# The router's input in an encoder layer's mixing stage: h turned on VectorE after a trip through DRAM, in place of transposes on TensorE

## The chip, the cores and the metric

The kernel runs on one core of a Trainium2 chip, in float32. The metric is the time of one execution on the device, in microseconds (us). TensorE multiplies matrices, VectorE, ScalarE and GpSimd (POOL in the profile) do the elementwise work, and SyncE (SP) issues most of the DMAs. Each engine works through its own instructions in order, and engines wait for one another by semaphores.

## The reference

One encoder layer over 2048 and 1024 tokens of 1024 features. Two mixers (a state-space scan and a diagonal recurrence) give 512 columns each; the second is gated. A projection, a residual and a layer norm follow, then a router with 16 experts, two of them for each token, and a second norm. What matters here is the middle:

```python
y_s5 = y * sigmoid(y @ w_glu + b_glu)                      # the gate, 512 columns
mix = concatenate([y_ssd, y_s5], axis=-1) @ w_out[i]
x = layer_norm(ALPHA * x + g1 * mix, ln1_g[i], ln1_b[i])
h = x * (1.0 + sc2) + sh2
probs = softmax(h @ w_router + b_router)                   # the router's logits: this change
f = moe(h, probs, ...)                                     # reads h and the chosen experts' weights
x = layer_norm(ALPHA * x + g2 * f, ln2_g[i], ln2_b[i])
```

## The kernel before

The program runs stage after stage: projections, the two mixers, the mixing stage (`mix_out`), the choice of experts (`route`), the experts with the last norm. A stage ends with the semaphores' clearing, so the next starts when all engines have ended it. The change touches `mix_out` alone, and the host's layout of `w_router`.

`mix_out` goes over the 3072 tokens in 6 blocks of 512 rows (`NWIDE`, index `m`), each of 4 tiles of 128 rows (`TPW`, index `a`; `n` counts the 24 tiles). For a block, SyncE loads the two mixers' outputs by quadrant: four loads put a quarter of the columns each on 32 partitions (`load_y`, into `yb` and `ya`), so that VectorE's transposes of 32x32 squares give the columns on the partitions (`turn_y`, L1604 and L1607). SyncE also loads the block's rows of x (`load_x`, L1539).

TensorE, in the order that `in_order` writes out for it and for ScalarE: for a block the gate's products (`turn_gate`, L1680, 32 of the profile's matmuls), then for each tile the products with `wo` (`products`, L1689, 32 matmuls in three pieces). Between the pieces lie the logits of the tile two before (`logits`, L1709, then `summed`, L1714, which adds up the four partial sums in `part`), and at a tile's end the transposes of h of the tile before (`turn_h`, L1701, 8 of them into two PSUM banks). The first tile's products also wait for the router's weights (`wr_here`).

ScalarE makes the sigmoids of the gate (L1740, into `sg`), scales w_out once at the start (L1783), and per tile: copies out the partial logits (L1766) and their sum (L1773), scales v for the last norm (L1752), stores v and h to DRAM (L1755 and L1758), and moves the transposed h out of PSUM into `ht` (L1762).

VectorE multiplies sigmoid and y (L1616, four per block), turns the next block's y, and normalizes per tile: two products with g1 that free the banks (L1630, L1631), the residual (L1633), the statistics (L1636, L1639), then, when GpSimd has the root, L1641, L1642 and L1643. Its steps are counted in the semaphore `ln`. GpSimd makes the root (L1583, L1585) and then h from v in two instructions (L1592, L1595), 24 times. Two buffers each serve v, h and the product's banks.

Of the kernel before, what the change touches and what calls it, by code (L numbers as in the profile page):

```python
# [16 lines left out]
ALU = mybir.AluOpType  # L17
ACT = mybir.ActivationFunctionType
AX = mybir.AxisListType

P = 128
D = 1024
SAMPLE, PROMPT = 2048, 1024
TOK = SAMPLE + PROMPT
KT = D // P
WIDE = 512
NWIDE = TOK // WIDE
WIDE_SAMPLE = SAMPLE // WIDE
TPW = WIDE // P
NT = TOK // P  # L30
# [21 lines left out]
NE, NG, EPG, DE = 16, 4, 4, 512  # L52
STREAMS, BLK = 2, 64
SQ = 32
QUADS = P // SQ
# [1443 lines left out]
def mix_out(nc, C, S, y_ssd, yg, x, mod, W, v_dram, h_dram):  # L1499


    TURNS = NWIDE // 2
    KY = SSD // P
    WR = 32
    YG = WIDE // SQ
    with ExitStack() as ctx:
        sb = lambda n, s: ctx.enter_context(nc.sbuf_tensor("mix_" + n, s, F32))
        wg, wo, wr = sb("wg", [P, KY, SSD]), sb("wo", [P, KT, D]), sb("wr", [P, KT, WR])
        norm_w, b_glu = sb("norm_w", [P, KY]), sb("b_glu", [P, KY])
# [3 lines left out]
        xt = sb("xt", [P, 2, TPW, D])  # L1513
        yt, gt, sg = sb("yt", [P, 2, KT, WIDE]), sb("gt", [P, KY, WIDE]), sb("sg", [P, KY, WIDE])
        v, h, ht = sb("v", [P, 2, D]), sb("h", [P, 2, D]), sb("ht", [P, KT, P])
        kept_v = sb("kept_v", [P, 2, D])
        stats, mean = sb("stats", [P, 2, 6]), sb("mean", [P, 2, 2])
        flat = lambda a: a.rearrange("p a n -> p (a n)")
        gate_here, wg_here, wo_here, wr_here, scale_here, norm_here, ya_here, yb_here, one_added, y_turned, wo_ready, glu_mm, taken, gated, mixed, mix_read, ln, rooted, h_made = (
            S(n) for n in ("gate_here", "wg_here", "wo_here", "wr_here", "scale_here", "norm_here", "ya_here", "yb_here", "one_added", "y_turned", "wo_ready", "glu_mm", "taken", "gated", "mixed", "mix_read", "ln", "rooted", "h_made"))  # L1520
        h_turned, h_taken, routed, kept, v_scaled = (S(n) for n in ("h_turned", "h_taken", "routed", "kept", "v_scaled"))
        x_here, v_stored, h_stored = ([S(f"{n}{j}") for j in range(2)] for n in ("x_here", "v_stored", "h_stored"))
# [4 lines left out]
        with nc.Block() as block:  # L1527
            @block.sync
            def _(sp):
                def load_y(m):  # L1530
                    wide = bass.ds(m * WIDE, WIDE) if not isinstance(m, int) else slice(m * WIDE, (m + 1) * WIDE)
                    for to, of, here in ((yb, yg, yb_here), (ya, y_ssd, ya_here)):
                        for b in range(QUADS):
                            own = slice(b * SSD // QUADS, (b + 1) * SSD // QUADS)
                            sp.dma_start(to[b * SQ:(b + 1) * SQ], of[wide, own].rearrange("(g q) n -> q g n", q=SQ)).then_inc(here, 16)

                def load_x(m, j):
                    wide = bass.ds(m * WIDE, WIDE) if not isinstance(m, int) else slice(m * WIDE, (m + 1) * WIDE)
                    sp.dma_start(xt[:, j], x[wide, :].rearrange("(a p) n -> p a n", p=P)).then_inc(x_here[j], 16)  # L1539

                load_y(0)
                sp.dma_start(wo[:].rearrange("p k n -> p (k n)"), W["w_out"]).then_inc(wo_here, 16)
                load_x(0, 0)
                for s in range(2):
                    for kind, to, here in ((4, scale, scale_here), (2, g1, norm_here), (3, shift, norm_here)):
                        sp.dma_start(to[:, s, :], mod[s:s + 1, kind * D:(kind + 1) * D].to_broadcast([P, D])).then_inc(here, 16)
                sp.dma_start(ln_g[:], W["ln1_g"].to_broadcast([P, D])).then_inc(norm_here, 16)
                sp.dma_start(ln_b[:], W["ln1_b"].to_broadcast([P, D])).then_inc(norm_here, 16)
                sp.wait_ge(wr_cleared, 1)
                sp.dma_start(wr[:, :, 0:NE], W["w_router"].rearrange("(k p) n -> p k n", p=P)).then_inc(wr_here, 16)  # L1550
                sp.wait_ge(y_turned, 2)
                load_y(1)
                load_x(1, 1)
                with sp.Fori(1, TURNS) as t:
                    for j in range(2):
                        m = t * 2 + j
                        sp.wait_ge(y_turned, m * 2)
                        sp.nop(nofuse=True)
                        load_y(m)
                        sp.wait_ge(ln, (m - 1) * TPW * LN)  # L1560
                        sp.nop(nofuse=True)
                        load_x(m, j)

            @block.gpsimd
            def _(pool):
# [9 lines left out]
                with pool.Fori(0, TURNS) as t:  # L1575
                    for j in range(2):
                        s = pool.snap(seq_of(t, WIDE_SAMPLE // 2))
                        for a in range(TPW):
# [6 lines left out]
                            pool.tensor_tensor(mean[:, r, 1:2], mean[:, r, 1:2], C.minus_half[:], ALU.pow).then_inc(rooted, 1)  # L1585
                            pool.wait_ge(h_turned, (n - r) * 2)
                            pool.nop(nofuse=True)
                            pool.wait_ge(h_stored[r], (t * 2 + j) * 32 + a // 2 * 16)
# [9 lines left out]
            def _(dve):  # L1598
# [3 lines left out]
                def turn_y(m, j):  # L1602
# [4 lines left out]
                    dve.transpose(turned_to(yt[:, j, 0:KY, :]), squares(ya)).then_inc(y_turned, 1)  # L1607

                def turn(t, last):
                    steps = Steps(dve, ln, t, 2 * TPW * LN)  # L1610
                    for j in range(2):
                        m = dve.snap(t * 2 + j) if not isinstance(t, int) else t * 2 + j
                        s = dve.snap(seq_of(t, WIDE_SAMPLE // 2)) if not isinstance(t, int) else seq_of(t, WIDE_SAMPLE // 2)
                        for k in range(KY):
                            dve.wait_ge(taken, m * KY + k + 1)
                            dve.tensor_tensor(yt[:, j, KY + k, :], sg[:, k, :], gt[:, k, :], ALU.mult).then_inc(gated, 1)  # L1616
                        if not (last and j):
# [4 lines left out]
                        for a in range(TPW):  # L1622
# [15 lines left out]
                            dve.nop(nofuse=True)  # L1638
                            steps.done(dve.bn_aggr(mean[:, r, :], flat(stats[:])))  # L1639
                            dve.wait_ge(rooted, (m * TPW + a + 1) * 2)  # L1640
                            steps.then(dve.tensor_scalar(v[:, r, :], v[:, r, :], mean[:, r, 0:1], mean[:, r, 1:2], ALU.subtract, ALU.mult))  # L1641
# [4 lines left out]
                turn_y(0, 0)  # L1646
                with dve.Fori(0, TURNS - 1) as t:
                    turn(t, False)
                turn(TURNS - 1, True)

            def in_order(turn_gate, products, turn_h, logits, summed):
# [21 lines left out]
            def _(pe):  # L1673
# [20 lines left out]
                def turn_h(m, a):  # L1694
                    n = m * TPW + a
                    pe.wait_ge(h_made, n * 2 + 2)
                    pe.wait_ge(h_taken, n * 2)
                    pe.wait_ge(kept, n)
                    for q in range(2):
                        for k in range(4):  # L1700
                            tr = pe.transpose(C.bank[6 + q][:, k * P:(k + 1) * P], h[:, a % 2, (q * 4 + k) * P:(q * 4 + k + 1) * P], C.ident[:])  # L1701
                        tr.then_inc(h_turned, 1)

                def logits(m, a):
                    n = m * TPW + a
                    pe.wait_ge(h_taken, n * 2 + 2)
                    for r in range(2):
                        for q in range(4):
                            mul = pe.matmul(C.bank[6][q * WR:(q + 1) * WR, 0:P], wr[:, q * 2 + r, :], ht[:, q * 2 + r, :], start=r == 0, stop=r == 1)  # L1709
                    mul.then_inc(parted, 1)  # L1710

                def summed(m, a):
                    pe.wait_ge(part_kept, m * TPW + a + 1)
                    pe.matmul(C.bank[6][:, P:P + NE], part[:], pick[:], start=True, stop=True).then_inc(routed, 1)  # L1714

# [3 lines left out]
                pe.wait_ge(wo_ready, KY)  # L1719
                pe.wait_ge(wr_here, 16)  # L1720
                wide(0, 0, first=True)
# [7 lines left out]
                summed(NWIDE - 1, TPW - 2)  # L1729
                turn_h(NWIDE - 1, TPW - 1)  # L1730
                logits(NWIDE - 1, TPW - 1)
# [3 lines left out]
            def _(act):  # L1735
                def turn_gate(m, j):
                    act.wait_ge(gated, m * KY)
                    for c in range(KY):
                        act.wait_ge(glu_mm, m * KY + c + 1)
                        act.activation(sg[:, c, :], C.bank[c % 2][:, :], ACT.Sigmoid, bias=b_glu[:, c:c + 1]).then_inc(taken, 1)  # L1740

# [3 lines left out]
                def turn_h(m, a):  # L1745
# [12 lines left out]
                    act.dma_start(h_dram[rows, :], h[:, r, :]).then_inc(h_stored[r], 16)  # L1758
                    act.wait_ge(parted, n)
                    for q in range(2):  # L1760
                        act.wait_ge(h_turned, n * 2 + q + 1)
                        act.activation(ht[:, q * 4:q * 4 + 4, :].rearrange("p k n -> p (k n)"), C.bank[6 + q][:, :], ACT.Copy).then_inc(h_taken, 1)  # L1762

# [659 lines left out]
def layout(a):  # L2423

    a = dict(a)
# [17 lines left out]
    a["s5_w_glu"] = t(by_quadrant(by_column).reshape(P, -1))  # L2443
    a["b_router"] = a["b_router"].reshape(1, NE)

    by_state = lambda x: t(x.reshape(2, PAIRS, 2, N5).transpose(2, 3, 1, 0).reshape(P, 2 * PAIRS))
# [25 lines left out]
```

## Time and profile before

| | us |
|---|---|
| median of 3 runs (3385.11 to 3385.87) | 3385.27 |
| the profiled execution | 3386.7 |
| its span in the profile | 3384.9 |
| TensorE busy in the span | 2942.8 (87%) |
| VectorE, ScalarE, GpSimd busy | 1813.9, 660.3, 844.2 |
| mean granted clock of TensorE | 0.937 |

Between the span and the execution's own time lie 1.8 us. A busy time is a share of the whole span, over stages with different limits; the mixing stage lies between about 1531 and 2047 us of it. A row of a timeline gives the start, the length, the engine, the line and the operation with its tiles (out<-in) and sizes, and in brackets for how long the engine had been idle and what ended that; a row may join several instructions (x and their count). PE is TensorE's products, PEld its loading of weights, DVE VectorE, ACT ScalarE, ACTq and SPq the issuing of DMAs by ScalarE and SyncE. A granted clock of 1.00 is 2.4 GHz, one of 0.5 is 1.2 GHz.

### The profile page before, as it was taken

What the parts mean: (1) busy time and instruction counts of PE and PEld (TensorE: products, weight loads), DVE (VectorE), ACT (ScalarE), POOL (GpSimd) and SP (SyncE); (2) the same over time, 40 slices, a digit from 0 to 9 for tenths busy, and PEclk for the clock granted to TensorE, in tenths of its full rate; (3) what the DMA queues carried; (4) which work ended last, traced back from release to release, by engine and by line L of the source; (5) the groups of instructions that cost most, each with busy time, mean ns of one, the idle gap of its engine ahead of it and who ended that gap; (6) DMA issues with size and microseconds to landing.
All of it is one profiled execution on the core that took longest, in us unless ns stands there. A gap on an engine that the chain in (4) does not pass through costs nothing. (4 is left out here: it accounts for less than half of the span.)

```text
span 3384.9 us, 40168 instructions
## 1 busy us (share of the span) xinstructions
PE 2942.8 (87%) x12196; PEld 1352.3 (40%) x12196; DVE 1813.9 (54%) x3255; ACT 660.3 (20%) x1496; POOL 844.2 (25%) x872
## 2 busy tenths in 40 slices
PE   8999999987799760985999992899999999999990
PEld 3444444446566510552444442333333333334430
DVE  3134133248688787642545546455555555555556
ACT  1011111124489700111111110000000000000006
POOL 1000000003354410421232321333333333333323
PEclk9999999998899985997999996999999999999995
DMA  6110211027444340349333113353446446354238
GB/s 254 50 50 31 81 59 41 38 87 209 162 127 137 117 200 12 112 128 260 105 100 112 75 63 160 101 178 102 127 146 195 128 126 198 75 169 126 60 99 304
DMA packets 167684, 414.95 MB, mean 123 GB/s; under 512 B 17685, under 2 KB 86037, under 8 KB 158757
## 3 DMA queue, kind: packets, MB, share of 16 engines
q1 hardware_dynamic: 127000, 315.89, 27.3%
q0 software_dynamic: 19712, 58.74, 8.8%
q10 hardware_dynamic: 20882, 39.16, 3.1%
q8 instruction: 52, 0.85, 0.1%
q14 instruction: 38, 0.31, 0.0%
HBM read 889.26 MB, written 122.16 MB: 299 GB/s over the span
## 5 line engine op out<-in xcount | busy, mean ns | idle before, releaser
L2238 PE MATMUL bank<-wg,exp_ht 128*64 128x512 f32 x1792 | 396.7, 595 | 18.3 <-DVE exp_ht L2309 17.1
L2238 PE MATMUL bank<-wu,exp_ht 128*64 128x512 f32 x1792 | 396.7, 595 | 5.2 <-issue 5.2
L2251 PE MATMUL bank<-wd,exp_hid_t 128*64 128x512 f32 x1792 | 394.9, 592 | 4.4 <-DVE exp_out L2336 2.9
L2321 DVE STREAM_TRANSPOSE exp_hid_t<-exp_hid 32x128 f32<-32x128 f32 x896 | 360.3, 402 | 13.4
L1689 PE MATMUL bank<-mix_wo,mix_yt 128*128 128x512 f32 x768 | 347.4, 602 | 21.5 <-DMA mix_wr<-in_w_router 13.9
L474 PE MATMUL bank<-w_in,pro_ht 128*128 128x512 f32 x768 | 337.4, 592 | 0.0
L474 PE MATMUL bank<-pro_ht,w_in 128*128 128x512 f32 x768 | 336.4, 594 | 0.9 <-ACT pro_ht L536 0.9
L2205 POOL DMA_INDIRECT v<-exp_out,exp_sink x112 | 160.2, 1431 | 674.2 <-DVE exp_out L2337 390.2
L2316 DVE TENSOR_TENSOR exp_hid<-exp_silu,bank 128x512 f32<-128x512 f32 x56 | 38.5, 687 | 489.5 <-PE bank L2238 489.5
L2238 PEld LDWEIGHTS bank<-wg,exp_ht 128*64 128x64 f32 x1792 | 142.4, 138 | 261.9 <-issue 261.9
L2188 POOL DMA_INDIRECT exp_h<-h,exp_index x224 | 219.4, 979 | 97.8 <-issue 53.9
L2238 PEld LDWEIGHTS bank<-wu,exp_ht 128*64 128x64 f32 x1792 | 142.3, 138 | 249.5 <-issue 249.5
L2251 PEld LDWEIGHTS bank<-wd,exp_hid_t 128*64 128x64 f32 x1792 | 142.2, 137 | 247.2 <-issue 247.2
L2277 ACT ACTIVATE exp_silu<-bank 128x512 f32<-128x512 f32 x56 | 33.4, 597 | 1046.5 <-PE bank L2238 1046.5
L1689 PEld LDWEIGHTS bank<-mix_wo,mix_yt 128*128 128x128 f32 x768 | 141.7, 192 | 183.9 <-issue 172.2
L474 PEld LDWEIGHTS bank<-pro_ht,w_in 128*128 128x128 f32 x768 | 143.7, 190 | 174.8 <-issue 173.7
L474 PEld LDWEIGHTS bank<-w_in,pro_ht 128*128 128x128 f32 x768 | 142.4, 190 | 161.0 <-issue 161.0
L665 POOL MEMSET bas_zero<- 128x512 f32 x1 | 0.5, 524 | 713.3 <-POOLq L79 713.3
L318 DVE TENSOR_SCALAR pro_ht<-bank,pro_scale,pro_shift 128x512 f32<-128x512 f32 x40 | 32.4, 809 | 234.2 <-PE bank L424 234.2
L349 DVE SCALAR_TENSOR_TENSOR pro_acc<-pro_raw,pro_cw,pro_acc 128x512 f32<-128x512 f32 x192 | 141.8, 751 | 5.7
L2309 DVE STREAM_TRANSPOSE exp_ht<-exp_h 128x1024 f32<-128x1024 f32 x56 | 114.7, 2049 | 15.1 <-DMA exp_h<-h,exp_index 13.3
L333 DVE COPY pro_raw<-bank 128x2 f32<-128x2 f32 x32 | 4.9, 152 | 213.5 <-PE bank L474 213.5
(345 smaller groups left out, 3727.1 us busy)
## 6 DMA issues: line engine op xcount, KB each, us to landing
wg<-in_w_gate SPq DMA_DIRECT2D x112, 2048.0 KB
wu<-in_w_up SPq DMA_DIRECT2D x112, 2048.0 KB
wd<-in_w_down SPq DMA_DIRECT2D x112, 2048.0 KB
ada_wt<-in_w_ada SPq DMA_DIRECT2D x8, 2048.0 KB, 10.5
pro_xt<-in_x SPq DMA_DIRECT2D x6, 2048.0 KB, 9.8
mix_xt<-in_x SPq DMA_DIRECT2D x6, 2048.0 KB, 8.1
v<-mix_kept_v ACTq DMA_DIRECT2D x24, 512.0 KB, 2.6
h<-mix_h ACTq DMA_DIRECT2D x24, 512.0 KB, 3.5
```

Source lines behind the costliest of these rows:

```text
L318: dve.tensor_scalar(ht[:, m % 2, k, :], turned[k % 2][:, :], scale[:, s, k:k + 1], shift[:, s, k:k + 1], ALU.mult, ALU.add).then_inc(h_rea ...
L349: tap = dve.scalar_tensor_tensor(out=acc[:, n % 2, :], in0=x_k, scalar=cw[:, c, k:k + 1], in1=acc[:, n % 2, :], op0=ALU.mult, op1=ALU.add)
L474: mul = pe.matmul(ring[o % RING][:, :], left, right, start=k == 0, stop=k == KT - 1)
L1689: mul = pe.matmul(C.bank[2 + 2 * (a % 2) + q][:, :], yt[:, j, k, a * P:(a + 1) * P], wo[:, k, q * WIDE:(q + 1) * WIDE], start=k == 0, stop ...
L2188: pool.indirect_dma_start(out=h[:, j, a, :], out_offset=None, in_=h_dram.rearrange("t (b n) -> (t b) n", b=QUADS), in_offset=bass.Indirect ...
L2205: pool.indirect_dma_start(out=v_dram, out_offset=bass.IndirectOffsetOnAxis(ap=sink[:, j, s:s + 1], axis=0), in_=out[rows, j, :], in_offset ...
L2238: mul = pe.matmul(bank[rows, :], ht[:, j, k, rows], of[:, s, k * DE:(k + 1) * DE], start=k == 0, stop=k == KT - 1)
L2251: mul = pe.matmul(bank[rows, :], hid_t[:, j, k, rows], wd[:, s, k * D + q * WIDE:k * D + (q + 1) * WIDE], start=k == 0, stop=k == KD - 1)
L2277: act.activation(silu[:], gate_b[:, :], ACT.Silu).then_inc(silu_done, 1)
L2309: dve.transpose(ht[:, j].rearrange("p k (a q) -> p a k q", a=QUADS), h[:, j].rearrange("p a (i k) -> p a k i", k=KT)).then_inc(turned, 1)
L2316: dve.tensor_tensor(hid[:], silu[:], up_b[:, :], ALU.mult).then_inc(hid_done, 1)
L2321: square = dve.transpose(hid_t[to * SQ:(to + 1) * SQ, j, :, of * SQ:(of + 1) * SQ], f[of * SQ:(of + 1) * SQ])
```

## The change

TensorE no longer transposes h, and ScalarE no longer moves it out of PSUM. h, which was stored to DRAM anyway for the experts, is loaded back: for each tile SyncE waits for its store, and for the turn of the tile before, and issues four loads, a quarter of the columns each onto 32 partitions of the new `hq` (`load_h`). VectorE turns it by squares into `ht`, with one transpose instruction, inside the next tile's norm: after the statistics, ahead of the wait for GpSimd's root (the new `turn_h` of VectorE). The logits wait for that turn. The host lays the router's weights out to match the order of columns that this gives.

TensorE waits for the router's weights at its first logits, no longer ahead of the first products. The sigmoids are written to where the gated y goes, and multiplied in place; `sg` is gone. `kept` (the logits' sum copied out) is now waited for ahead of the next sum. VectorE's first turn over two blocks is written out ahead of its loop. On SyncE the loads of h stand behind the loads of y and x of a coming block, in one order. The diff, with most context left out:

```diff
@@ -1511,14 +1511,15 @@
...
         xt = sb("xt", [P, 2, TPW, D])
-        yt, gt, sg = sb("yt", [P, 2, KT, WIDE]), sb("gt", [P, KY, WIDE]), sb("sg", [P, KY, WIDE])
+        yt, gt = sb("yt", [P, 2, KT, WIDE]), sb("gt", [P, KY, WIDE])
         v, h, ht = sb("v", [P, 2, D]), sb("h", [P, 2, D]), sb("ht", [P, KT, P])
+        hq = sb("hq", [P, P // SQ, D // QUADS])
         kept_v = sb("kept_v", [P, 2, D])
...
-        h_turned, h_taken, routed, kept, v_scaled = (S(n) for n in ("h_turned", "h_taken", "routed", "kept", "v_scaled"))
+        h_back, h_turned, routed, kept, v_scaled = (S(n) for n in ("h_back", "h_turned", "routed", "kept", "v_scaled"))
         x_here, v_stored, h_stored = ([S(f"{n}{j}") for j in range(2)] for n in ("x_here", "v_stored", "h_stored"))
...
@@ -1538,6 +1539,18 @@
...
 
+                def load_h(m, a):
+                    n = m * TPW + a
+                    rows = bass.ds(n * P, P) if not isinstance(n, int) else slice(n * P, (n + 1) * P)
+                    sp.wait_ge(h_stored[a % 2], m * 32 + a // 2 * 16 + 16)
+                    sp.nop(nofuse=True)
+                    if not isinstance(n, int) or n:
+                        sp.wait_ge(h_turned, n)
+                        sp.nop(nofuse=True)
+                    for b in range(QUADS):
+                        own = slice(b * D // QUADS, (b + 1) * D // QUADS)
+                        sp.dma_start(hq[b * SQ:(b + 1) * SQ], h_dram[rows, own].rearrange("(g q) n -> q g n", q=SQ)).then_inc(h_back, 16)
+
                 load_y(0)
...
@@ -1547,10 +1560,12 @@
...
                 sp.wait_ge(wr_cleared, 1)
-                sp.dma_start(wr[:, :, 0:NE], W["w_router"].rearrange("(k p) n -> p k n", p=P)).then_inc(wr_here, 16)
+                sp.dma_start(wr[:, :, 0:NE], W["w_router"]).then_inc(wr_here, 16)
                 sp.wait_ge(y_turned, 2)
...
                 load_x(1, 1)
+                for a in range(TPW - 1):
+                    load_h(0, a)
                 with sp.Fori(1, TURNS) as t:
...
@@ -1560,6 +1575,12 @@
...
                         load_x(m, j)
+                        load_h(m - 2, TPW - 1)
+                        for a in range(TPW - 1):
+                            load_h(m - 1, a)
+                load_h(NWIDE - 2, TPW - 1)
+                for a in range(TPW):
+                    load_h(NWIDE - 1, a)
 
...
@@ -1583,8 +1604,6 @@
...
                             pool.tensor_tensor(mean[:, r, 1:2], mean[:, r, 1:2], C.minus_half[:], ALU.pow).then_inc(rooted, 1)
-                            pool.wait_ge(h_turned, (n - r) * 2)
-                            pool.nop(nofuse=True)
                             pool.wait_ge(h_stored[r], (t * 2 + j) * 32 + a // 2 * 16)
...
@@ -1606,6 +1625,15 @@
...
 
+                def turn_h(n):
+
+                    dve.wait_ge(h_back, n * 16 * QUADS + 16 * QUADS)
+                    dve.nop(nofuse=True)
+                    if not isinstance(n, int) or n:
+                        dve.wait_ge(parted, n)
+                        dve.nop(nofuse=True)
+                    dve.transpose(turned_to(ht[:]), squares(hq)).then_inc(h_turned, 1)
+
                 def turn(t, last):
...
@@ -1613,7 +1641,7 @@
...
                             dve.wait_ge(taken, m * KY + k + 1)
-                            dve.tensor_tensor(yt[:, j, KY + k, :], sg[:, k, :], gt[:, k, :], ALU.mult).then_inc(gated, 1)
+                            dve.tensor_tensor(yt[:, j, KY + k, :], yt[:, j, KY + k, :], gt[:, k, :], ALU.mult).then_inc(gated, 1)
                         if not (last and j):
...
@@ -1637,6 +1665,8 @@
...
                             steps.done(dve.bn_aggr(mean[:, r, :], flat(stats[:])))
+                            if not isinstance(m, int) or m * TPW + a:
+                                turn_h(m * TPW + a - 1)
                             dve.wait_ge(rooted, (m * TPW + a + 1) * 2)
...
@@ -1644,9 +1674,11 @@
...
                 turn_y(0, 0)
-                with dve.Fori(0, TURNS - 1) as t:
+                turn(0, False)
+                with dve.Fori(1, TURNS - 1) as t:
                     turn(t, False)
                 turn(TURNS - 1, True)
+                turn_h(NT - 1)
 
...
@@ -1692,18 +1724,14 @@
...
                 def turn_h(m, a):
-                    n = m * TPW + a
-                    pe.wait_ge(h_made, n * 2 + 2)
-                    pe.wait_ge(h_taken, n * 2)
-                    pe.wait_ge(kept, n)
-                    for q in range(2):
-                        for k in range(4):
-                            tr = pe.transpose(C.bank[6 + q][:, k * P:(k + 1) * P], h[:, a % 2, (q * 4 + k) * P:(q * 4 + k + 1) * P], C.ident[:])
-                        tr.then_inc(h_turned, 1)
+                    pass
 
...
                     n = m * TPW + a
-                    pe.wait_ge(h_taken, n * 2 + 2)
+                    if isinstance(n, int) and n == 0:
+                        pe.wait_ge(wr_here, 16)
+                    pe.wait_ge(h_turned, n + 1)
+                    pe.wait_ge(part_kept, n)
                     for r in range(2):
...
@@ -1711,13 +1739,13 @@
...
                     pe.wait_ge(part_kept, m * TPW + a + 1)
+                    pe.wait_ge(kept, m * TPW + a)
                     pe.matmul(C.bank[6][:, P:P + NE], part[:], pick[:], start=True, stop=True).then_inc(routed, 1)
...
                 pe.wait_ge(wo_ready, KY)
-                pe.wait_ge(wr_here, 16)
                 wide(0, 0, first=True)
...
@@ -1727,7 +1755,6 @@
...
                 summed(NWIDE - 1, TPW - 2)
-                turn_h(NWIDE - 1, TPW - 1)
                 logits(NWIDE - 1, TPW - 1)
...
@@ -1737,7 +1764,7 @@
...
                         act.wait_ge(glu_mm, m * KY + c + 1)
-                        act.activation(sg[:, c, :], C.bank[c % 2][:, :], ACT.Sigmoid, bias=b_glu[:, c:c + 1]).then_inc(taken, 1)
+                        act.activation(yt[:, j, KY + c, :], C.bank[c % 2][:, :], ACT.Sigmoid, bias=b_glu[:, c:c + 1]).then_inc(taken, 1)
 
...
@@ -1756,10 +1783,6 @@
...
                     act.dma_start(h_dram[rows, :], h[:, r, :]).then_inc(h_stored[r], 16)
-                    act.wait_ge(parted, n)
-                    for q in range(2):
-                        act.wait_ge(h_turned, n * 2 + q + 1)
-                        act.activation(ht[:, q * 4:q * 4 + 4, :].rearrange("p k n -> p (k n)"), C.bank[6 + q][:, :], ACT.Copy).then_inc(h_taken, 1)
 
...
@@ -2442,6 +2465,7 @@
...
     a["b_router"] = a["b_router"].reshape(1, NE)
+    a["w_router"] = t(a["w_router"].reshape(QUADS, KT, SQ, NE).transpose(0, 2, 1, 3).reshape(P, KT, NE))
 
...
```

## Rows read from the trace of the kernel before

**Rows 1.** One stretch: length; PE, PEld, DVE, ACT, POOL busy; granted clock; DMA

```profile
1732.00:1810.00 78.00, 76.42 (x264) 35.73 (x264) 40.45 (x43) 12.99 (x24) 22.50 (x16) 1.00 0.37 108
```

**Rows 2.** TensorE's timeline of one block: start, length, line, tiles, idle before

```profile
1716.87 13.90 PE L1680 MATMUL bank<-mix_gt,mix_wg 128*128 128x512 f32 x32
1732.27 7.13 PE L1689 MATMUL bank<-mix_wo,mix_yt 128*128 128x512 f32 x16 [1.50 <-DVE mix_yt L1616]
...
1747.10 1.04 PE L1701 MATMUL bank<-ident,mix_h 128*128 128x128 f32 x8
1747.97 7.03 PE L1689 MATMUL bank<-mix_wo,mix_yt 128*128 128x512 f32 x16
```

**Rows 3.** Timelines of ScalarE, TensorE and VectorE from the first products on

```profile
1562.66 4.25 ACT L1783 ACTIVATE mix_wo<-mix_wo,mix_norm_w 128x1024 f32<-128x1024 f32 x4
...
1575.97 24.34 PE L1689 MATMUL bank<-mix_wo,mix_yt 128*128 128x512 f32 x50 [13.94 <-DMA mix_wr<-in_w_router]
...
1586.96 2.31 DVE L1607 STREAM_TRANSPOSE mix_yt<-mix_ya 128x2048 f32<-128x2048 f32 x1 [3.51 <-DMA mix_ya<-y_ssd]
...
1654.35 7.13 PE L1689 MATMUL bank<-mix_wo,mix_yt 128*128 128x512 f32 x16 [1.50 <-DVE mix_yt L1616]
```

**Rows 4.** Timelines of VectorE, GpSimd and ScalarE around one tile

```profile
1685.09 0.69 DVE L1630 TENSOR_TENSOR mix_v<-bank,mix_g 128x512 f32<-128x512 f32 x1 [6.78 <-PE bank L1689]
...
1690.33 0.81 DVE L1641 TENSOR_SCALAR mix_v<-mix_v,mix_mean 128x1024 f32<-128x1024 f32 x1 [1.06 <-POOL mix_mean L1585]
...
1696.29 2.36 POOL L1595 TENSOR_TENSOR mix_h<-mix_h,mix_shift 128x1024 f32<-128x1024 f32 x1
...
1698.81 0.40 ACTq L1758 DMA_DIRECT2D h<-mix_h  x1
```

**Rows 5.** DMAs: tiles, queue, count, KB each, median us to landing

```profile
v<-mix_kept_v ACTq DMA_DIRECT2D x24, 512.0 KB, 2.6
h<-mix_h ACTq DMA_DIRECT2D x24, 512.0 KB, 3.5
...
fwd_z<-zs SPq DMA_DIRECT2D x24, 256.0 KB, 2.6
...
mix_ya<-y_ssd SPq DMA_DIRECT2D x24, 256.0 KB, 8.4
```

**Rows 6.** SyncE's timeline: its issues of x and yb

```profile
1725.07 0.39 SPq L1539 DMA_DIRECT2D mix_xt<-in_x  x1
1737.09 1.91 SPq L1535 DMA_DIRECT2D mix_yb<-yg  x4
```

**Rows 7.** Timelines of VectorE and GpSimd at a block's end

```profile
1723.64 1.22 DVE L1643 TENSOR_TENSOR mix_v<-mix_v,mix_ln_b 128x1024 f32<-128x1024 f32 x1
1724.78 6.18 DVE L1616 TENSOR_TENSOR mix_yt<-mix_sg,mix_gt 128x512 f32<-128x512 f32 x3
...
1727.81 2.61 POOL L1595 TENSOR_TENSOR mix_h<-mix_h,mix_shift 128x1024 f32<-128x1024 f32 x1
```

**Rows 8.** TensorE among the experts, after idling; one stretch's granted clock

```profile
2980.46 8.92 PE L2238 MATMUL bank<-wu,exp_ht 128*64 128x512 f32 x32 [5.20 <-issue]
...
2981.00:2989.00 8.00, 8.00 (x32) 2.80 (x30) 0.00 (x0) 0.00 (x0) 5.00 (x6) 0.80 0.37 69
...
3289.31 7.09 PE L2251 MATMUL bank<-wd,exp_hid_t 128*64 128x512 f32 x32 [2.93 <-DVE exp_out L2336]
```

**Rows 9.** Timelines of ScalarE and VectorE at a block's first tile

```profile
1745.52 0.40 ACTq L1758 DMA_DIRECT2D h<-mix_h  x1
...
1747.63 0.69 DVE L1630 TENSOR_TENSOR mix_v<-bank,mix_g 128x512 f32<-128x512 f32 x1 [10.76 <-PE bank L1689]
```

**Rows 10.** Timelines of TensorE and ScalarE at the stage's end

```profile
2041.57 1.97 PE L1701 MATMUL bank<-ident,mix_h 128*128 128x128 f32 x8 [10.62 <-POOL mix_h L1595]
2044.23 1.08 PE L1709 MATMUL bank<-mix_ht,mix_wr 128*32 128x128 f32 x16 [0.69 <-ACT mix_ht L1762]
...
2046.41 0.18 ACT L1773 ACTIVATE logits<-bank 128x16 f32<-128x16 f32 x1 [0.76 <-PE bank L1714]
```

## The prediction

> **What bounds the kernel now.** The page's chain of waits ends in the experts, which the change doesn't touch, so I read the stage itself: its stretches by engine, then TensorE's timeline, then the other engines around one tile. Blocks of 512 rows are alike; in a stretch of 78.00 us TensorE is busy for 76.42 at a granted clock of 1.00 [rows 1]. Its timeline shows a block: 13.90 us of gate products, a gap of 1.50 until VectorE's last gate multiply, then four tiles of products with the router's logits between, and at a tile's end 8 transposes of h that hold the next products back by 1747.97 - 1747.10 = 0.87 us [rows 2]. A block takes 1732.27 - 1654.35 = 77.92 us [rows 2, 3]. So TensorE bounds the stage; VectorE, ScalarE and GpSimd have slack in every tile.
>
> **What the change removes.** 24 x 0.87 = 20.9 us of TensorE [rows 2]; two ScalarE evictions a tile, which were hidden; and the wait for the router's weights: TensorE stood 13.94 us and began the products at 1575.97 [rows 3]. The wait that ends last is now that for ScalarE's scaled w_out, 1562.66 + 4.25 = 1566.9 [rows 3], 9 us earlier. The weights' load still writes 64-byte pieces and lands long before the first logits. In-place sigmoids cost nothing: the same instruction, another tile.
>
> **What it adds: a loop through DRAM.** VectorE turns h of tile n-1 inside tile n, between the statistics and the normalization. It works in order, so the rest of tile n's norm, and GpSimd's h of tile n behind it, wait until h of n-1 is back; h of n then makes the same trip ahead of tile n+1's norm. Step by step:
> - turn: L1607 moves 2048 columns in 2.31 us [rows 3]; 1024 take half, 1.2 with the wait.
> - norm and h: from L1641's start at 1690.33 to L1595's end at 1696.29 + 2.36 = 1698.65, 8.3 us [rows 4]. The wait of 1.06 for GpSimd's root [rows 4] now lies under the turn.
> - store: ScalarE issues it 0.16 us later [rows 4]. It lands in 2.6 when no other is just ahead, as v's do; h's took 3.5 right behind v's [rows 5]. Where the loop sets the pace, v's is issued well before h is made, so 2.6.
> - SP wakes and computes an address in 1725.07 - 1724.86 = 0.21 us [rows 6, 7]; with a second wait 0.25.
> - four loads of 128 KB: four issues take SP 1.91 us, 0.52 apart [rows 6], so the last starts 1.56 us after the first. No row has just this load. The nearest from below is one load of 256 KB on an empty queue, 2.6 us; from above the loads of ya, 8.4 us behind four others [rows 5]. Nothing is queued ahead of h's, so I take 1.56 + 2.45 = 4.0, near the first, and keep both ends. I allow 0.1 for VectorE to wake.
>
> Round trip 0.16 + 2.6 + 0.25 + 4.0 + 0.1 = 7.1; the loop 1.2 + 8.3 + 7.1 = **16.6 us a tile**, against 1747.10 - 1732.27 = 14.8 us of TensorE without transposes [rows 2]. The loop sets the pace within a block, and TensorE waits the difference, 1.8 us, at the logits, which need the turn.
>
> The Trainium skill, "DMA: Bandwidth & Descriptors" (Anatomy of one DMA), gives a transfer about 2.0 us plus its bytes over 436 GB/s, fitted on another path than this; that makes an estimate of 3.2 us for the store and 1.56 + 2.3 for the loads. The rows have 2.6 for a store of 512 KB; by the page the loop would be 0.5 us longer and the sum below about +50.
>
> **At a block's end.** From tile 3's turn: turn and norm to L1643's end, 1.2 + 3.3 (0.81 + 2 x 1.22 and gaps [rows 4, 7]). Then VectorE's four gate multiplies. Three that ran beside GpSimd's two h instructions took 6.18 us, ending just after the second of those [rows 7]; alone, VectorE takes 0.69 for a 128x512 [rows 4]. Before, this lay beside TensorE's gate products, since tile 3's norm was early; now it is late. So the next products start 1.2 + 3.3 + 6.2 + 0.7 = 11.4, with waits 11.5 us after tile 3's turn. TensorE ends tile 3 about 7 us before that turn (4.2 to the statistics [rows 4], 3 idle) and its gate products 13.9 later: it idles some 5 us. After 5.20 idle the granted clock was 0.80 over the next stretch and 32 matmuls took 8.92 us; after 2.93 idle they took 7.09 [rows 8]. So 2 us for a lower clock once a block, nothing for the stalls of 1.8. Tile 0 reaches VectorE 15.4 us after its products begin (1732.27 to 1747.63 [rows 2, 9]). Its turn waits for h of the last tile, whose store ScalarE issues behind the logits' copies and v's store, 2.1 us before VectorE reads tile 0 [rows 9]: -2.1 + 3.5 + 0.25 + 4.0 + 0.1 = 5.7 us after.
>
> The Trainium skill, "SBUF — State Buffer" (two separate sides), says that a VectorE operation with two SBUF inputs and a GpSimd one that reads SBUF exclude each other for a whole instruction. The 6.18 us agree. In-place gates still have two SBUF inputs, so by that rule they are held again, which is why the rival without it gets little.
>
> **What is moved past.** On SP the y loads now stand behind h's third load of a block, so they start about 2 us before tile 3's turn and need over 10 us (1.91 for the first issues, 8.4 for ya [rows 5, 6]): they land about when the gates end, and TensorE needs the turned y only four tiles later. The x loads stay more than half a block ahead. GpSimd loses a wait. No engine but VectorE has work behind a new wait that is late.
>
> **The sum.**
> - First block: VectorE first turns y of block 1, done at 1586.96 + 2.31 = 1589.3 [rows 3]; TensorE has tile 0 ready at about 1566.9 + 32 x 24.34 / 50 = 1582.5 [rows 3], so 7 us of the start are lost here. h of tile 0 is made 13.6 us later (1685.09 to 1698.65 [rows 4]) and back 7.1 later, at 1610.0; two loops and 11.5 make 1654.7, against 1654.35 [rows 3]: +0.3.
> - Four blocks: 3 x 16.6 + 11.5 + 15.4 + 2.0 + 5.7 = 84.4 against 77.92: 4 x 6.5 = +26.
> - Last block, from its first products: 15.4 + 2.0 + 5.7 + 3 x 16.6 = 72.9 to the last tile's turn, 1.2 + 8.3 to its h, 7.1 back, 1.2 turned, and 2.4 (2044.23 to 2046.6 [rows 10]) to the last logits: 93.1, against 2046.6 - (1732.27 + 3 x 77.92) = 80.6 [rows 2, 10]: +12.5.
>
> Together **+39 us**. The profiled execution took 3386.7, 1.4 above the median of the runs: 3425.7 there, **3424** as a median.
>
> **Rivals.**
> - *The loop stays under TensorE's pace: faster.* It decides at a round trip of 14.8 - 1.2 - 8.3 = 5.3 us. Then 20.9 come off, some 3 at the start (tile 0 ended near 1592, and VectorE is free at 1589.3), and the tail gives 4 back (trip and turn, 6.5, for 2044.23 - 2041.57 = 2.7 [rows 10]): -20, 3365 as a median. For it: each single transfer is 2.6. Against: two in a row and four issues make 7. Chance 0.10.
> - *The gates aren't held and the clock stays up.* The products then start 15.4 us after the gate products began, as before [rows 2], 8 after the turn instead of 11.5: 5 x (3.5 + 2.0) less, +11, 3397. Against it the 6.18 and the 8.92. 0.12.
> - *The loads are slow*, nearer the row of 8.4: each microsecond is paid once a tile, 24 in all. At 6.0: +87, 3472. 0.12.
> - *It balances*: round trip near 5.5, +0, 3385. 0.06.
>
> **How the numbers follow.** The forecast has 0.60. Faster comes from the first rival alone, 0.10; no change from the fourth and the edges of the first two, 0.08; slower 0.82. The bound for these, 0.2% (7 us), is about what a measurement of this kernel can tell from no change. The range leaves out the faster rival and the slowest loads: low with loads of 2.8 us and half of the block-end costs (39 - 29 - 14, 3381), high with loads of 5.8 (+43, 3467).
>
> **What would show it.** In the changed profile: no transposes of h on TensorE; products from about 1567; VectorE's turn of h taking 1.2 us, behind an idle of about 3 us that h's load ends; successive turns 16.6 us apart in a block; TensorE idle about 1.8 us before the logits and 5 us before a block's products, with a lower granted clock after it; gates of 2.8 us; the last logits some 11 us after the last h. Turns without idle before them, or TensorE over 95% busy in a block, would make the prediction wrong; so would loads that land in under 3 us or over 6.

## The result and the profile after

The changed kernel takes 3437.42 us (median of four runs, 3435.91 to 3439.00), the kernel before 3385.57 beside it: a ratio of 1.015 (95% interval 1.0135 to 1.0165), slower by 52 us where 39 were forecast, inside the range of 3381 to 3467. The profiled execution's span is 3434.9 us against 3384.9.

Where the 50 us lie is seen best in TensorE's instructions of the stage, grouped by line: line, engine, operation, tiles, sizes, count; then busy us and mean ns of one; then the idle time just ahead of them, in us, with what ended it. First the kernel before:

```profile
L1689 PE MATMUL bank<-mix_wo,mix_yt 128*128 128x512 f32 x768 | 347.4, 602 | 21.5 <-DMA mix_wr<-in_w_router 13.9 <-DVE mix_yt L1616 7.5
...
L1701 PE MATMUL bank<-ident,mix_h 128*128 128x128 f32 x192 | 25.9, 279 | 11.1 <-POOL mix_h L1595 11.1
L1709 PE MATMUL bank<-mix_ht,mix_wr 128*32 128x128 f32 x384 | 15.9, 285 | 1.5 <-ACT mix_ht L1762 1.5
```

and the changed kernel:

```profile
L1721 PE MATMUL bank<-mix_wo,mix_yt 128*128 128x512 f32 x768 | 361.1, 625 | 29.3 <-DVE mix_yt L1644 24.4 <-ACT mix_wo L1806 4.9
...
L1737 PE MATMUL bank<-mix_ht,mix_wr 128*32 128x128 f32 x384 | 17.6, 308 | 55.6 <-DVE mix_ht L1635 46.7 <-issue 8.8
```

The transposes are gone, 20.9 us (24 x 0.87 [rows 2]; most of the rest of the row's 25.9 is time shared with the products beside them) and the 11.1 of idle ahead of them, and so is the wait for the router's weights, 13.9. In their place TensorE idles 55.6 us instead of 1.5 ahead of the logits, nearly all of it for VectorE's turn of h: 8.8 lie ahead of the first logits and 22.1 at the stage's end, where 10.6 of the old 11.1 stood ahead of the transposes, and the rest within the blocks. It idles 24.4 instead of 7.5 ahead of a block's products, for the gates. And the same 768 products take 361.1 us instead of 347.4, since the clock was granted lower for more of them. Idle +54.1 and +7.8, busy +13.7 and +1.7, less 32.0: some 45 of the 50.

TensorE's timeline of a block after, to lay beside [rows 2] (start, length, engine, line, operation, count; in brackets the idle time before and what ended it):

```profile
1745.12 8.77 PE L1721 MATMUL bank<-mix_wo,mix_yt 128*128 128x512 f32 x16 [4.05 <-DVE mix_yt L1644]
1753.83 0.65 PE L1737 MATMUL bank<-mix_ht,mix_wr 128*32 128x128 f32 x16
...
1769.60 0.64 PE L1737 MATMUL bank<-mix_ht,mix_wr 128*32 128x128 f32 x16 [0.97 <-DVE mix_ht L1635]
...
1786.59 0.64 PE L1737 MATMUL bank<-mix_ht,mix_wr 128*32 128x128 f32 x16 [2.20 <-DVE mix_ht L1635]
...
1830.27 8.83 PE L1721 MATMUL bank<-mix_wo,mix_yt 128*128 128x512 f32 x16 [5.08 <-DVE mix_yt L1644]
```

The block takes 1830.27 - 1745.12 = 85.2 us (77.92 before); the four blocks from the second to the fifth average 86.0. Sixteen products after the idle take 8.77 instead of the 7.13 of [rows 2], at a granted clock of 0.81, a mean over the two levels, 1.2 and 2.4 GHz.

The loop that the prediction added up can be read off one round: VectorE's turn, the rest of the norm, GpSimd's h, ScalarE's store, SyncE's loads, and the next turn.

```profile
1699.47 1.25 DVE L1635 STREAM_TRANSPOSE mix_ht<-mix_hq 128x1024 f32<-128x1024 f32 x1 [3.18 <-DMA mix_hq<-h]
1700.64 0.77 DVE L1671 TENSOR_SCALAR mix_v<-mix_v,mix_mean 128x1024 f32<-128x1024 f32 x1
...
1706.57 2.34 POOL L1614 TENSOR_TENSOR mix_h<-mix_h,mix_shift 128x1024 f32<-128x1024 f32 x1
...
1708.99 0.34 ACTq L1785 DMA_DIRECT2D h<-mix_h  x1
...
1712.00 2.23 SPq L1552 DMA_DIRECT2D mix_hq<-h  x4
...
1716.56 1.25 DVE L1635 STREAM_TRANSPOSE mix_ht<-mix_hq 128x1024 f32<-128x1024 f32 x1 [3.27 <-DMA mix_hq<-h]
```

From turn to turn 17.09 us, where TensorE's pace without transposes is 14.8; VectorE stands idle for 3.27 of them with tile n's statistics done and h of tile n-1 not back. Over the stage it is 80.4 us in 24 waits (7.67 of them ahead of the first turn, 12.15 ahead of the last), and one load takes a median of 2.6 us:

```profile
its engine sat idle before it (us, times) until:
  DMA mix_hq<-h: 80.4, 24
...
DMA to landing us min/median/max: 2.4/2.6/3.3
```

At a block's end, to lay beside [rows 7]: VectorE's four gate multiplies, and GpSimd's two h instructions in the same stretch.

```profile
1738.28 6.78 DVE L1644 TENSOR_TENSOR mix_yt<-mix_yt,mix_gt 128x512 f32<-128x512 f32 x4
...
1738.51 2.66 POOL L1611 TENSOR_TENSOR mix_h<-mix_v,mix_scale 128x1024 f32<-128x1024 f32 x1 [5.82 <-DVE mix_v L1673]
1741.32 2.60 POOL L1614 TENSOR_TENSOR mix_h<-mix_h,mix_shift 128x1024 f32<-128x1024 f32 x1
```

### The profile page after: what moved, and what is told of

Same layout as the page of the kernel before. It is cut to its first block and busy times, and to the rows that moved or that the text cites. A ratio compares the mean times of both kernels' runs of the same rounds, so it can differ in the third digit from the quotient of the medians.

```text
span 3434.9 us, 39963 instructions
## 1 busy us (share of the span) xinstructions
PE 2943.3 (86%) x12004; PEld 1345.1 (39%) x12004; DVE 1842.7 (54%) x3279; ACT 634.0 (18%) x1448; POOL 842.9 (25%) x872
## 5 line engine op out<-in xcount | busy, mean ns | idle before, releaser
L2261 PE MATMUL bank<-wg,exp_ht 128*64 128x512 f32 x1792 | 396.9, 594 | 17.7 <-DVE exp_ht L2332 17.1
L1721 PE MATMUL bank<-mix_wo,mix_yt 128*128 128x512 f32 x768 | 361.1, 625 | 29.3 <-DVE mix_yt L1644 24.4
L1721 PEld LDWEIGHTS bank<-mix_wo,mix_yt 128*128 128x128 f32 x768 | 149.2, 200 | 210.8 <-issue 176.5
```

The source lines that it names most:

```text
L1721: mul = pe.matmul(C.bank[2 + 2 * (a % 2) + q][:, :], yt[:, j, k, a * P:(a + 1) * P], wo[:, k, q * WIDE:(q + 1) * WIDE], start=k == 0, stop ...
L2261: mul = pe.matmul(bank[rows, :], ht[:, j, k, rows], of[:, s, k * DE:(k + 1) * DE], start=k == 0, stop=k == KT - 1)
```

## Experiments

Theory: VectorE's wait for h, inside tile n's norm, closes a loop of store and loads that is longer than TensorE's tile; at a block's end it makes the gates late, and there GpSimd's h holds them. Rivals: the transfers cost the time wherever VectorE waits; the gates and the lower clock carry most of it; the start was worth its 9 us. The first four kernels ran on one chip, where the kernel before had a median of 3390.74 us; the last on another, 3387.86. A ratio is the time over that of the kernel before on the same chip.

**The turn one tile later.** VectorE turns h of tile n-2 in tile n, and the logits follow a tile later, so the trip has a whole tile more. The same work in all.

```diff
-                            if not isinstance(m, int) or m * TPW + a:
-                                turn_h(m * TPW + a - 1)
+                            if not isinstance(m, int) or m * TPW + a >= 2:
+                                turn_h(m * TPW + a - 2)
...
-                        of = (m, a - 2) if a >= 2 else None if first else (m - 1, a + 2)
+                        of = (m, a - 3) if a >= 3 else None if first else (m - 1, a + 1)
...
+                    pe.wait_ge(kept, n)
```

(The trailing turn, logits and sums at the stage's end are added or moved accordingly.)

> The change with the turn, the logits and their sum one tile later: inside tile n's norm VectorE turns h of tile n-2, TensorE's logits are those of tile n-3. The same instructions, loads and bytes; only a loop of one tile becomes one of two. Loop theory: the trip of 17 us then has two tiles' time, VectorE waits for no load, TensorE sets the pace again at 14.8 us a tile and 74.5 us a block against 85.6 in the changed kernel; at the end the last two turns drain later, some 6 us; 3385 - 21 (transposes) - 2 (start) + 6 = about 3368. Rival, the added work itself (24 turns of 1.25 us on VectorE, 12.6 MB more of loads beside the others) costs the time whatever the order: stays near 3430.

3372.32 us (3367.30 to 3373.58), ratio 0.9935 (0.9921 to 0.9948): faster than the changed kernel and the kernel before. One block by engine (length; busy time of TensorE, its weight loads, VectorE, ScalarE, GpSimd, each with its count of instructions; granted clock; DMA share; GB/s), then TensorE's start of that block and a turn in it, and over the stage VectorE's waits for h and TensorE's group of products:

```profile
1722.60:1797.30 74.70, 72.92 (x232) 32.38 (x232) 44.78 (x46) 8.65 (x16) 22.50 (x16) 1.00 0.50 141
```

```profile
1722.64 7.13 PE L1722 MATMUL bank<-mix_wo,mix_yt 128*128 128x512 f32 x16 [1.77 <-DVE mix_yt L1644]
1729.71 0.64 PE L1739 MATMUL bank<-mix_ht,mix_wr 128*32 128x128 f32 x16
...
1756.65 1.25 DVE L1635 STREAM_TRANSPOSE mix_ht<-mix_hq 128x1024 f32<-128x1024 f32 x1
...
  DMA mix_hq<-h: 10.9, 2
...
L1722 PE MATMUL bank<-mix_wo,mix_yt 128*128 128x512 f32 x768 | 344.5, 602 | 14.1 <-DVE mix_yt L1644 9.2 <-ACT mix_wo L1810 4.9
```

TensorE is busy for 72.92 of 74.70 us at full clock; turn and logits have no idle ahead of them, and over the stage VectorE waits for h twice, not 24 times. Every transfer is still made, and its time is gone from the path: the dependence cost it, not the traffic. From the block's 85.2 us to 74.7, and 65 us in all, lie the loop, the late gates and the lower clock together.

**Four loads made eight.** Each load of h is issued once more ahead of the real ones, into a spare tile; only work is added.

```diff
-                    for b in range(QUADS):
+                    for to, b in ((hq2, 0), (hq2, 1), (hq2, 2), (hq2, 3), (hq, 0), (hq, 1), (hq, 2), (hq, 3)):
...
-                    dve.wait_ge(h_back, n * 16 * QUADS + 16 * QUADS)
+                    dve.wait_ge(h_back, n * 32 * QUADS + 32 * QUADS)
```

> The change with each of the four loads of h issued a second time, into a spare tile and ahead of the first; the turn waits for all eight. Loop theory: four more issues of 0.5 us lie on every trip, about 2.1 us a tile, 24 times: 3437 + 50 = 3487, and successive turns in a block 19.1 us apart instead of 17.0. Rival, the loads cost by their bytes beside other transfers or are mostly hidden behind TensorE: under 10 us more.

3510.41 us (3508.01 to 3514.35), ratio 1.035 (1.0335 to 1.0366). SyncE's issues, the turn that waits for them, and the next turn:

```profile
1786.27 3.71 SPq L1552 DMA_DIRECT2D mix_hq<-h  x8
...
1793.27 1.25 DVE L1635 STREAM_TRANSPOSE mix_ht<-mix_hq 128x1024 f32<-128x1024 f32 x1 [4.76 <-DMA mix_hq<-h]
...
1812.80 1.25 DVE L1635 STREAM_TRANSPOSE mix_ht<-mix_hq 128x1024 f32<-128x1024 f32 x1 [5.98 <-DMA mix_hq<-h]
...
mix_hq<-h SPq DMA_DIRECT2D x192, 128.0 KB, 3.0
```

3510.41 - 3437.42 = 73 us, 3.0 a tile (by the ratios 1.035 and 1.015 it is 68 us, 2.8), where 50 were expected. Within a block turns are 20.1 us apart on average instead of 17.0, and from a block's last turn to the next block's first 37.8 instead of 34.7: the longer trip is paid in every round. Part of it is the clock. Where TensorE's stall was not followed by a lower clock, turns are 19.1 to 19.6 apart (16.6 to 17.1 in the changed kernel); in the other tiles, 19.8 to 21.4. So the trip itself grew by some 2.5 us, not by the 2.1 of the issues alone, because the loads also land later with eight in a row (median 3.0 us instead of 2.6, the last 3.5). What makes them slower was not separated.

**GpSimd's h after the gates.** At a block's last tile GpSimd begins h only when the next block's gates are multiplied.

```diff
                         for a in range(TPW):
...
+                            if a == TPW - 1 and not (last and j):
+                                pool.wait_ge(gated, (t * 2 + j + 2) * KY)
+                                pool.nop(nofuse=True)
```

(GpSimd's last turn over two blocks is written out for it.)

> The change with GpSimd's h of a block's last tile held back until VectorE has made the next block's four gate multiplies. Nothing waits for that h before the store, which ScalarE issues half a tile later. If two-input operations of VectorE are held by GpSimd's (6.78 us for four gates at a block's end): the four take 2.8 us, the last sigmoid then ends the wait, TensorE idles 1.5 to 2 us before a block's products instead of 4 to 5, and its clock stays up: 5 x (3 + 1.7), about 3414. Rival, the gates are slow for another reason, as that they work in place: four gates stay at 6.8 us, 3437.

3413.70 us (3411.37 to 3422.12), ratio 1.0070 (1.0055 to 1.0085): 24 us less than the changed kernel (27 by the ratios), about half of its 52. VectorE, GpSimd and TensorE at a block's end:

```profile
1731.86 1.89 DVE L1651 TENSOR_TENSOR mix_yt<-mix_yt,mix_gt 128x512 f32<-128x512 f32 x3
1735.42 0.69 DVE L1651 TENSOR_TENSOR mix_yt<-mix_yt,mix_gt 128x512 f32<-128x512 f32 x1 [1.68 <-ACT mix_yt L1774]
...
1736.26 2.36 POOL L1614 TENSOR_TENSOR mix_h<-mix_v,mix_scale 128x1024 f32<-128x1024 f32 x1 [9.98 <-DVE mix_yt L1651]
...
1736.17 7.13 PE L1728 MATMUL bank<-mix_wo,mix_yt 128*128 128x512 f32 x16 [1.50 <-DVE mix_yt L1651]
```

Without GpSimd beside it, VectorE does three gates in 1.89 us instead of 6.18 [rows 7]; they still work in place, so that is not what made them slow. The gap is 1.50 again, as in [rows 2], and no lower clock follows (16 products in 7.13). Turns within a block stay 16.7 to 18.4 us apart: the loop is untouched, and keeps the kernel slower than before. The Trainium skill's "SBUF — State Buffer" (two separate sides) states that a VectorE operation with two SBUF inputs and a GpSimd one that reads SBUF exclude each other for a whole instruction. The runs agree, with 6.78 us for four gates beside GpSimd and 1.89 + 0.69 without.

**The start alone.** The kernel before, with the wait for the router's weights moved to the first logits and the sigmoids in place; its transposes stay.

```diff
+                    if isinstance(n, int) and n == 0:
+                        pe.wait_ge(wr_here, 16)
...
-                pe.wait_ge(wr_here, 16)
...
-                        act.activation(sg[:, c, :], C.bank[c % 2][:, :], ACT.Sigmoid, bias=b_glu[:, c:c + 1]).then_inc(taken, 1)
+                        act.activation(yt[:, j, KY + c, :], C.bank[c % 2][:, :], ACT.Sigmoid, bias=b_glu[:, c:c + 1]).then_inc(taken, 1)
```

> The kernel before with the change's other two parts alone: TensorE waits for the router's weights at its first logits, and the sigmoids are kept and multiplied in place. By the prediction's steps the products start 9 us earlier, but VectorE reads tile 0 only when it has turned y of block 1, some 3 us earlier than before, and the in-place sigmoids cost nothing: 3382. Rivals: the whole 9 us come through, 3376; or nothing, 3385.

3388.48 us (3384.70 to 3392.03), ratio 0.9992 (0.9983 to 1.0001): no change. TensorE and VectorE:

```profile
1566.74 29.92 PE L1689 MATMUL bank<-mix_wo,mix_yt 128*128 128x512 f32 x64 [4.93 <-ACT mix_wo L1784]
1604.47 1.97 PE L1701 MATMUL bank<-ident,mix_h 128*128 128x128 f32 x8 [7.82 <-POOL mix_h L1595]
1606.23 8.27 PE L1689 MATMUL bank<-mix_wo,mix_yt 128*128 128x512 f32 x16
...
1587.71 2.31 DVE L1607 STREAM_TRANSPOSE mix_yt<-mix_ya 128x2048 f32<-128x2048 f32 x1 [3.69 <-DMA mix_ya<-y_ssd]
1589.95 0.65 DVE L1630 TENSOR_TENSOR mix_v<-bank,mix_g 128x512 f32<-128x512 f32 x1
```

The products begin 9 us earlier than in [rows 3], and TensorE gives nearly all of it back: VectorE still has y of block 1 to turn and reads tile 0 only at 1589.95, three microseconds earlier than the 1592.98 of the kernel before. So TensorE stands 7.82 us for h and then runs 16 products in 8.27 instead of 7.13, at a lower clock. Block 1's products begin at 1654.08 instead of 1654.35 [rows 3].

**The turn behind the norm.** VectorE turns h of n-1 after the norm of tile n instead of ahead of it, so that no work of tile n waits.

```diff
-                            if not isinstance(m, int) or m * TPW + a:
-                                turn_h(m * TPW + a - 1)
                             dve.wait_ge(rooted, (m * TPW + a + 1) * 2)
...
                             steps.done(dve.tensor_tensor(v[:, r, :], v[:, r, :], ln_b[:], ALU.add))
+                            if not isinstance(m, int) or m * TPW + a:
+                                turn_h(m * TPW + a - 1)
```

> The changed kernel with VectorE's turn of h(n-1) moved behind the normalization of tile n instead of ahead of it; no work is left out. Theory (the loop through VectorE): the wait for h no longer delays the norm, so the turns find their load landed and VectorE doesn't idle ahead of them, and the gates are no longer late (gap before a block's products back to about 1.5 us instead of 4 to 5). But h(n-1) is now turned only 9.9 us after tile n's products end (4.2 to the statistics, 1.1 for the root, 3.3 norm, 1.25 turn), and TensorE reaches the logits 7.1 us after that end: it idles some 2.8 us before the logits of three tiles in a block. A block takes 72.9 + 1.5 + 3 x 2.8 = about 83 us instead of 86.0, and the time is 3437 - 5 x 3 - 3 = about 3419 us (3412 to 3430 with a lower clock after some of the stalls). Rival (the latency of the transfers alone counts, wherever VectorE waits): 3437 us, turns 17 us apart with idle before them.

3446.16 us (3444.14 to 3457.12), ratio 1.0179 (1.0158 to 1.0199): no faster than the changed kernel. The 3419 expected are missed by 27 us, and the time is nearer to the rival's 3437. TensorE's first logits of a block that stall and the next, then its groups, and the waits of VectorE's turn:

```profile
1706.36 0.64 PE L1737 MATMUL bank<-mix_ht,mix_wr 128*32 128x128 f32 x16 [3.05 <-DVE mix_ht L1635]
1706.93 3.70 PE L1721 MATMUL bank<-mix_wo,mix_yt 128*128 128x512 f32 x8
...
1724.21 0.64 PE L1737 MATMUL bank<-mix_ht,mix_wr 128*32 128x128 f32 x16 [3.06 <-DVE mix_ht L1635]
1724.79 5.40 PE L1721 MATMUL bank<-mix_wo,mix_yt 128*128 128x512 f32 x8
```

```profile
L1721 PE MATMUL bank<-mix_wo,mix_yt 128*128 128x512 f32 x768 | 360.4, 625 | 15.1 <-DVE mix_yt L1644 10.2 <-ACT mix_wo L1806 4.9
...
L1737 PE MATMUL bank<-mix_ht,mix_wr 128*32 128x128 f32 x384 | 17.2, 302 | 80.1 <-DVE mix_ht L1635 70.1 <-issue 10.0
```

```profile
  DMA mix_hq<-h: 14.7, 2
```

Its mechanism is as the theory said: VectorE finds h landed in 22 of 24 turns, the gates' share of the idle falls from 24.4 us to 10.2, and TensorE idles 3.05 before the logits of three tiles in a block (2.8 expected). Against the rival, VectorE no longer waits. But the price was set too low. A block takes 87.6 us on average instead of 83: 11.3 of idle instead of 9.9, and some 3.4 of lower clock. In all, the 768 products take 360.4 us, 15.9 more than the 344.5 of the kernel that turns a tile later; the eight products behind the second stall above show it, 5.40 us instead of 3.70. Moving the wait from VectorE to TensorE gained nothing here; of the kernels run, only the later use did.

## Why the prediction was right

Step by step, from the trace after:

| step | predicted, us | measured, us |
|---|---|---|
| turn of h, to the norm | 1.2 | 1.17 |
| norm and h | 8.3 | 8.27 |
| ScalarE's issue, the store's landing | 0.16 + 2.6 | 0.08 + 2.67 |
| SyncE wakes | 0.25 | 0.34 |
| four loads, from the first issue | 4.0 | 4.40 (1.92 to the last issue, 2.48 to land) |
| VectorE wakes | 0.1 | 0.16 |
| the loop | 16.6 | 17.09 (16.6 to 18.3; mean 17.0) |
| tile 3's turn to the next products | 11.5 | 11.21 |
| products to tile 0's turn | 23.1 | 23.18 |
| a block | 84.4 | 86.0 (85.2 to 87.0) |
| the last block | 93.1 | 94.1 |

**The loop.** It sets the pace, as forecast; the kernel that turns one tile later and the one with eight loads show it from both sides. Two terms were small: SyncE's wake by 0.1 and the loads by 0.4 in this round, where the last of the four issues comes 1.92 us after the first instead of 1.56. In the round behind 1797.81 it comes after 1.50 and takes 2.75 to land, 4.25 in all. Three loops of 17.0 instead of 16.6 are 1.2 us a block. The first rival fell with them: its round trip of 5.3 us is 7.6. The Trainium skill's "DMA: Bandwidth & Descriptors" (Anatomy of one DMA), fitted on another path, gives about 2.0 us plus the bytes over 436 GB/s, an estimate of 3.2 us for this store. It landed in 2.67, so the row was the better price.

**The block's end.** The gates take 6.78 us, TensorE idles 4.05 to 5.24 ahead of a block's products, and a lower clock follows each time. All three were forecast; the "gates of 2.8 us" in the prediction's list of signs contradict its own sum, which has 6.2 + 0.7, and 6.78 came. The kernel with GpSimd's h behind the gates takes the three away for 24 to 27 us. The second rival, gates that aren't held, had 5 x 5.5 = 27.5 for that and fell in the changed kernel. The kernel that lifts the hold still stands 17 us above the rival's 3397; it keeps the loop and the stalls, and how the 17 divide was not measured.

**Nothing for the stalls: wrong.** The prediction had no cost of clock for TensorE's stalls ahead of the logits, since after 2.93 us of idle in [rows 8] 32 products ran at full clock. Here four of the nine stalls of 1.8 to 2.3 us were followed by a lower one:

```profile
1717.86 1.08 PE L1737 MATMUL bank<-mix_ht,mix_wr 128*32 128x128 f32 x16 [2.29 <-DVE mix_ht L1635]
1718.87 4.81 PE L1721 MATMUL bank<-mix_wo,mix_yt 128*128 128x512 f32 x8
...
1717.70:1723.70 6.00, 5.84 (x27) 2.90 (x27) 3.25 (x4) 0.28 (x1) 2.39 (x2) 0.72 0.01 3
```

Eight products take 4.81 instead of 3.70, at a granted clock of 0.72 on average. Such tiles stretch the loop itself, to 18.3 and 17.5 us in the two blocks that took 86.3 and 87.0. The rows of the first show the way:

```profile
1895.77 0.33 ACTq L1782 DMA_DIRECT2D v<-mix_kept_v  x1
1896.60 1.00 ACTq L1785 DMA_DIRECT2D h<-mix_h  x1
...
1905.39 1.25 DVE L1635 STREAM_TRANSPOSE mix_ht<-mix_hq 128x1024 f32<-128x1024 f32 x1 [3.14 <-DMA mix_hq<-h]
```

ScalarE copies and stores v only behind the logits' sum, which comes behind these eight products. In the four tiles v's store is issued 0.76 to 0.91 us ahead of h's, not 2.44 as in the round above, and h's takes 3.0 to 3.9 us to land instead of 2.67. The prediction had counted on v's store going out well before.

**The start.** Predicted to lose 7 of the 9 us and to keep two; the start alone shows that it keeps next to none, since there the step left out the lower clock after TensorE's stand. In the changed kernel tile 0 is reached at 1592.66, behind the turn of y and 3.4 us after the 1589.3 of the sum; 2.4 of these are a later start of the stage, told below:

```profile
1569.98 36.77 PE L1721 MATMUL bank<-mix_wo,mix_yt 128*128 128x512 f32 x80 [4.93 <-ACT mix_wo L1806]
1615.58 1.08 PE L1737 MATMUL bank<-mix_ht,mix_wr 128*32 128x128 f32 x16 [8.83 <-issue]
...
1590.42 2.31 DVE L1626 STREAM_TRANSPOSE mix_yt<-mix_ya 128x2048 f32<-128x2048 f32 x1 [3.46 <-DMA mix_ya<-y_ssd]
1592.66 0.65 DVE L1658 TENSOR_TENSOR mix_v<-bank,mix_g 128x512 f32<-128x512 f32 x1
```

Leaving that later start aside, the first block cost 2.4 us more than the +0.3 of the sum: 1.0 here, 0.9 in the first trip, 0.9 in two loops, less 0.3 at the gates. 2.4 there, 6.4 in four blocks and 1.0 in the last make 9.8 of the 11 us by which the span's +50 exceeds +39. The stage also began 2.4 us later than in the profile before (its first load is issued at 1533.8 instead of 1531.4); in other runs of kernels with the same earlier stages it began at 1531.9 to 1536.2, so that is no part of the change. The stages behind it took 1.2 less, which closes the sum: 9.8 + 2.4 - 1.2 = 11.0.

**Left open.** Why some of the 2 us stalls lower the clock and others don't. The stall's length alone does not decide it: in the kernel with the turn behind the norm 16 stalls of 3.05 to 3.12 us lie ahead of logits, and eight of them, nearly every second one, were followed by a lower clock (eight products in 5.40 to 6.09 us instead of 3.70).

## What to carry to other kernels

Before an operation is moved from the bounding engine to one with slack, follow the data once around: if the engine that now waits also makes the next round's input, the trip through DRAM is a loop, and its length against the bound's pace decides, however little any engine is busy. The cure is a later use: turned one tile later, the same change with the same transfers takes 0.9935 of the time before instead of 1.015. An engine that is relieved at one place and stands at the next has gained nothing, so ask of each removed wait what is late next.

## What was not expected of the hardware

- Of nine stalls of 1.8 to 2.3 us four, of 1.90 to 2.29, were followed by a lower granted clock (0.72 over the 6 us behind one), and of 16 stalls of 3.05 to 3.12 eight, where 2.93 us of idle among the experts had none. The five idles of 4.05 to 5.24 us ahead of a block's products were followed by one each time (0.70 to 0.81 over 16 products).
- Eight loads of 128 KB issued in a row land in a median of 3.0 us each, four in 2.6.
- A store of 512 KB issued 0.76 to 0.91 us behind another landed in 3.0 to 3.9 us, one issued 2.44 us behind in 2.67; it was TensorE's lower clock that brought the two together.
